# Three-way attention: the scaling of a unit's probabilities placed ahead of the next unit's readings in VectorE's order

## The edit

In the loop of `dve_nsa`, `post(u - 1)` is called ahead of the readings of unit u (and ahead of the part of the output projection that VectorE takes over), instead of behind them. For the last unit, after which there is nothing to read, the call stays where it was. No instruction is added or taken out, and the other engines' programs are the same.

```diff
@@ -2393,6 +2393,8 @@
                         back_cmp(hp - 1)
                     if u == NT:
                         eng.wait_ge(tab_rest, 32)
+                    if u:
+                        post(u - 1)
                     for o, (w, g) in enumerate(READ):
                         table = tab2[:, hp + 4 * g, :] if hp else early[:, 6 + g, :]
                         m = cw(i) if w == CMP else n
@@ -2412,7 +2414,7 @@
                     dve_head_out(eng, HG - 1)
                 if u - 2 in EARLY2_AT:
                     dve_early2(eng, EARLY2_AT.index(u - 2) + 1)
-                if 1 <= u <= NU:
+                if u == NU:
                     post(u - 1)
                 if u == 1:
                     dve_early2(eng, 0)
```

## The program it belongs to

```python
p_c = masked_softmax(s_c, valid_c)
o_c = jnp.einsum('bghtn,bgnd->bghtd', p_c, vc)
...
p_s = masked_softmax(s_s, (dist_s >= 0)[:, :, None])
o_s = jnp.einsum('bghtl,bgtld->bghtd', p_s, vs_g)
...
p_w = masked_softmax(s_w, valid_w)
o_w = jnp.einsum('bghtk,bgkd->bghtd', p_w, vw)
return gblk[..., 0:1] * o_c + gblk[..., 1:2] * o_s + gblk[..., 2:3] * o_w
```

## The kernel as it stood

| | |
|---|---|
| median of three runs | 3547.51 us (3544.27 to 3548.74) |
| profiled execution, its own time | 3551.97 us |
| its span | 3550.2 us |
| mean granted TensorE clock | 0.985 |
| TensorE busy | 3418.5 us (96%) |
| VectorE busy | 1625.4 us (46%) |
| ScalarE busy | 1270.6 us (36%) |
| GpSimd busy | 1369.8 us (39%) |

### Its profile

How to read it: one execution, slowest core, us unless ns; L and a number is a source line. 1 busy time by engine, 2 the same in 40 slices (tenths; PEclk the granted TensorE clock), 3 DMA queues, 4 the chain that set the end, 5 groups by cost and what they waited for, 6 DMA issues and landing times. The chain is left out here.

```text
span 3550.2 us, 48150 instructions
## 1 busy us (share of the span) xinstructions
PE 3418.5 (96%) x17664; PEld 2718.9 (77%) x17664; DVE 1625.4 (46%) x2836; ACT 1270.6 (36%) x2160; POOL 1369.8 (39%) x595
## 2 busy tenths in 40 slices
PE   8999999999999999999999999989999999899998
PEld 6888866688878888766788878757888787578886
DVE  4442444644245433353644255864331458743312
ACT  3222346422232223355322244463222444642223
POOL 3444222244434443322344433304444433034444
PEclk9999999999999999999999999999999999999999
DMA  5233321222222223211223232102332322012322
GB/s 179 96 97 97 112 66 40 68 95 95 95 90 95 95 95 124 78 60 36 83 95 98 95 122 73 67 19 77 95 100 92 124 84 73 14 65 95 100 94 96
DMA packets 86350, 308.32 MB, mean 87 GB/s; under 512 B 11157, under 2 KB 11669, under 8 KB 84798
## 3 DMA queue, kind: packets, MB, share of 16 engines
q1 hardware_dynamic: 86206, 306.37, 26.3%
HBM read 301.59 MB, written 4.74 MB: 86 GB/s over the span
## 5 line engine op out<-in xcount | busy, mean ns | idle before, releaser
L338 POOL TENSOR_TENSOR wL<-ring,wH 128x1024 fp32r<-128x1024 f32 x515 | 1260.2, 2447 | 2107.9 <-ACT wH L328 2053.0
L288 PE MATMUL bank<-hH,wH 128*128 128x512 f32 x2448 | 966.9, 395 | 11.1 <-DVE yT L977 4.8
L328 ACT ACTIVATE wH<-ring 128x1024 fp32r<-128x1024 f32 x523 | 549.3, 1050 | 1153.8 <-PE bank L290 975.4
L290 PE MATMUL bank<-hH,wL 128*128 128x512 f32 x2448 | 955.5, 390 | 0.0
L289 PE MATMUL bank<-hL,wH 128*128 128x512 f32 x2448 | 955.3, 390 | 0.0
L288 PEld LDWEIGHTS bank<-hH,wH 128*128 128x128 f32 x2448 | 461.0, 188 | 113.2 <-issue 6.1
L290 PEld LDWEIGHTS bank<-hH,wL 128*128 128x128 f32 x2448 | 460.8, 188 | 97.5
L289 PEld LDWEIGHTS bank<-hL,wH 128*128 128x128 f32 x2448 | 461.1, 188 | 94.1 <-issue 1.7
L288 PE MATMUL bank<-guH,wH 128*128 128x512 f32 (+1 forms) x1292 | 502.9, 389 | 2.3 <-ACT early L1373 1.4
L290 PE MATMUL bank<-guH,wL 128*128 128x512 f32 (+1 forms) x1292 | 496.3, 384 | 0.0
L289 PE MATMUL bank<-guL,wH 128*128 128x512 f32 (+1 forms) x1100 | 418.8, 381 | 0.0
(11 more groups left out here) (332 smaller groups left out, 3973.3 us busy)
## 6 DMA issues: line engine op xcount, KB each, us to landing
ring<-in_w SPq DMA_DIRECT2D x376, 512.0 KB, 3.6
ring<-in_down SPq DMA_DIRECT2D x96, 448.0 KB, 3.3
ring<-in_down SPq DMA_DIRECT2D x48, 512.0 KB, 3.7
ring<-in_next SPq DMA_DIRECT2D x16, 512.0 KB, 3.7
mix<-in_table SPq DMA_DIRECT2D x2, 2560.0 KB
mix<-spread SPq DMA_DIRECT2D x4, 768.0 KB, 6.3
mix<-row SPq DMA_DIRECT2D x1, 2560.0 KB
spread<-mix SPq DMA_DIRECT2D x1, 2560.0 KB, 7.8
```

The lines of the kernel that those rows point to most:

```text
L288: eng.matmul(out, a, hi, start=first, stop=False)
L290: return eng.matmul(out, b, hi, start=False, stop=last)
L328: eng.activation(parts_of(n, per)[0][:, 0:width], ring[:, n % NSLOT, 0:width], ACT.Copy).then_inc(w_hi, 1)
L338: eng.tensor_tensor(l[:, 0:width], ring[:, n % NSLOT, 0:width], h[:, 0:width], ALU.subtract).then_inc(w_lo, 1)
```

## Timing with the edit

The kernel now needs 0.79% more time.

The changed kernel takes 3576.78 us (median of four runs, 3576.24 to 3577.23), against 3547.87 us (3544.27 to 3548.74) for the kernel before in the runs beside it: 28.9 us more, a ratio of 1.0079 with a 95% interval of 1.0067 to 1.0091.

The account below looks back on a forecast made before the run. TensorE was taken to bound the kernel in the three-way attention of the second block's two layers. Late transposes 17 us, lower clock 7 and first four units 6 summed to 30 us, giving 3577 us, range 3560 to 3592.

Parts of the forecast that it names:

- The gap: At units 6 and 10 of two layers, the transposes begin 4.3 us late behind the new chain; 17 us in all.
- The clock: TensorE's new gap of some 5 us lowers its clock; 1.7 us each, 7 us in all.
- The first four units: In each layer's first four units, where the chain is shorter, 3 us a layer is lost, 6 us.
- Nothing lost at unit 14: At unit 14 no scores follow, so the moved scaling costs nothing there.
- The other side: Chain hides behind TensorE's other work; 6.8 us of scaling waits go in both layers, giving 3534 us; faster 0.10.

## Looking back

### Why the prediction was right

**The forecast and the outcome.** 3577 us was forecast from 3547.5 us; the kernel took 3576.8 us, 28.9 us (ratio 1.0079) more than the kernel before.

**The main cause.** Each of the 16 units of a layer goes through TensorE's scores, VectorE's readings of them, ScalarE's exponentials, VectorE's scaling and TensorE's transposes; after four units TensorE multiplies by the values. With the scaling ahead of the readings, exponentials, scaling, readings, scores and transposes of neighbouring units form one chain. At most units behind the first four TensorE has other work to do meanwhile. It has none at units 6 and 10 of each layer: their exponentials begin only when the product with the values before them has ended, TensorE has by then used up its other work, and next in its program stand the scores, which need the readings. It stands idle there for 3.65 and 4.6 us in the second layer. Moving the scaling at these four places alone, of 30, made the kernel 24.6 us slower; putting it back at these four alone took 14.9 of the 28.9 us away; and leaving VectorE's order as changed at the four alone, but giving TensorE the ready transposes and projection tile ahead of the scores, brought 24.6 down to 10.0 us. The two figures for the four places, 24.6 and 14.9, differ for the most part because the places overlap with their neighbours: once TensorE is on time at units 6 and 10, it waits 1.29 us for the readings behind the scaling of units 7 and 11, in both layers, and some 5.4 us go that way. That the late start of the exponentials is most of what makes the place costly is shown for unit 6: brought ahead of the product's taking over in the changed kernel, they cut TensorE's gap there from 3.65 to 0.73 us, and the kernel took 3570.18 us, 6.6 less than the changed one. At unit 10 the gap shrank only from 4.6 to 2.8 us, and the scaling there took 3.50 us instead of 1.40, beside an instruction of GpSimd.

**The gap, forecast as 4.3 us a place.** This is how much later the transposes of unit 6 or 10 would begin. It was built from the durations of the scaling (1.99 us), the readings (2.76 us) and the tail of the scores (0.6 us), laid end to end behind the last exponential. From the scores of unit 7 to the transposes of unit 6 the trace shows 9.67 us instead of 5.29, and for unit 10 10.62 (3094.41 to 3105.03) instead of 6.23 (3074.63 to 3080.86): 4.4 us at either. The parts came out as forecast too: at unit 6 the scaling took 1.98 us from the last exponential on, the readings went on for 2.68 us more, and the transposes followed 0.78 us behind them. Busy times of whole engines could not have told this. VectorE is busy 46% of the span in both kernels.

**The clock, forecast as 1.7 us a place.** TensorE's new idle gap was to lower its clock and so lengthen the work behind it. The direction was right, the size too high. The granted clock of the changed kernel around unit 10 of the second layer, by stretches (us, busy us and instructions of each engine, PEclk, DMA share, GB/s):

```profile
3094.40:3097.90 3.50, 3.50 (x22) 2.07 (x20) 0.69 (x1) 3.38 (x11) 1.21 (x1) 1.00 0.00 0
3097.90:3102.50 4.60, 0.07 (x1) 0.00 (x0) 2.82 (x14) 2.94 (x9) 1.15 (x1) 0.81 0.37 118
3102.50:3105.00 2.50, 2.44 (x12) 1.98 (x12) 1.75 (x6) 2.50 (x11) 0.00 (x0) 0.50 0.00 0
3105.00:3106.20 1.20, 1.20 (x7) 1.18 (x7) 0.36 (x2) 0.98 (x4) 0.00 (x0) 0.50 0.00 0
3106.20:3109.70 3.50, 3.50 (x15) 2.82 (x14) 2.82 (x17) 0.74 (x2) 0.00 (x0) 0.81 0.02 5
```

TensorE is idle from 3097.9 us on (0.07 us busy in 4.6), and the clock falls within that gap from 1.00 to 0.50, the lower of its two levels, 1.2 instead of 2.4 GHz. It is back before the projection's tile ends. But part of the slow time is spent on scores that are held up by the readings anyway; it is the transposes and the first matmuls of the tile that pay. From the first to the second transposes it is 4.64 us (3105.03 to 3109.67) instead of 3.85 (3080.86 to 3084.71), 0.8 us; at unit 6 it is 4.85 (3073.95 to 3078.80) instead of 3.85 (3055.09 to 3058.94), 1.0 us. So this term of 7 us measured some 3.6. It was sized by the stretch at the lower clock after another gap, where the matmuls of a projection tile followed (0.43 us a piece instead of 0.23); it should have counted only work that was not waiting. The Trainium skill, "TensorE: Matmul & The Clock Gate", section "What's actually happening", has just these two states of the clock gate, half and full rate; the stretches here agree (0.50 and 1.00, and 0.81 where one holds both).

**The first four units, forecast as 3 us a layer.** From the first scores to the first product with the values the two traces give 4.3 and 1.7 us more, 6.0 together, as forecast; the 3 us were a guess without a sum, so the size is luck. That the moved scaling there is the cause is shown: in the three kernels with the scaling ahead in the first units, this stretch takes 79.0 to 80.1 us in both layers together; in the three with it behind, 73.0 to 73.3 us.

**Nothing lost at unit 14, nothing made up later.** No scores follow there, so the readings of unit 15 may come late. From the third product with the values to the last it takes 24.4 us in either kernel and either layer, so the delay from units 6 and 10 is still there at the end.

**The other side, 3534 us.** It rested on TensorE's waits for the scaling going away, with the chain hidden behind its other work. The waits did shrink, in the second layer from 6.8 to 2.7 us. But the same edit raised the waits for the readings from 4.0 to 15.7 us, so the gain was real and smaller than the price. A gain that the forecast left out lies here too. In the kernel before, the transposes of unit 4 wait 1.73 us for their scaling just ahead of the first product with the values, and in one of the two layers this product then ran for the most part at the lower clock (granted 0.56 from 2315.0 to 2318.8 us, against 1.00 for the same product in the other layer). First layer of the kernel before, and the same matmul in its second layer:

```profile
2314.21 0.92 PE L2208 MATMUL bank<-mats,mix 128*128 128x128 f32 x4 [1.73 <-DVE mix L2374]
...
2316.47 0.85 PE L2227 MATMUL bank<-mix 128*64 128x384 f32 x1
...
3044.94 0.49 PE L2227 MATMUL bank<-mix 128*64 128x384 f32 x1
```

That cost 1.7 us there. All three traced kernels with the scaling behind in the first units show it in one layer, and none of the three with the scaling ahead, where the wait is gone.

**What the sum hid.** The terms gave 30 us, the medians 28.9 us, the attention of the two traces 25.8 us. Of these four gaps of 4.4 are 17.6, the clock 3.6 and the first units 6.0; the 1.7 us of the first product go off, which makes 25.5. The closeness of 3577 to 3576.8 is partly luck: the clock was put 3 us too high, the 1.7 us were not seen, and the medians differ by 3 us more than the traces. The kernel before ran about 4 us above its median in the execution that was traced; where these 4 us lie no run shows.

### What to carry to other kernels

Before reordering an engine that isn't the bottleneck, write down the chain that the new order makes across engines, end to end, and lay it beside the busiest engine's program at each place of the loop: it costs only where that engine has nothing else at the head of its queue, and that can be a few iterations of many. If an engine must wait for such a chain, put ready work ahead of the waiting instruction: here an edit of TensorE's order alone took 14.5 us off a loss of 24.6. Losses of neighbouring places overlap, so undoing one place can give back less than it costs alone: here 14.9 us for the four places, against 24.6.

### What the runs showed of the hardware

A scaling on VectorE that ran beside an instruction of GpSimd took about as long as GpSimd's instruction, in two cases. In the kernel that brought the exponentials of units 6 and 10 forward, four scalings of 128x384 took 3.50 us while a 2.56 us subtraction of GpSimd (128x1024) ran, instead of 1.40 us, in both layers; that is 2.1 us more. That kernel moved the scaling of unit 10 into GpSimd's instruction and lost there most of what it had gained. The longest single scaling in it took 2512 ns, close to the GpSimd instruction's 2.56 us, where one of this size takes some 0.41 us otherwise. The longest of the changed kernel, 1306 ns, is a second case: a scaling of 128x128, whose shortest takes 274 ns, beside a 1.34 us instruction of GpSimd (at 2285.49 us). Minimum, median and maximum of L2374, of the kernel with the exponentials early and of the changed kernel:

```profile
L2374 DVE TENSOR_SCALAR mix<-mix x128: 272/411/2512, 2285.4 to 3131.5; 128x128 f32<-128x128 f32 x32, 128x256 f32<-128x256 f32 x32, 128x384 f32<-128x384 f32 x32, 128x512 f32<-128x512 f32 x32
...
L2374 DVE TENSOR_SCALAR mix<-mix x128: 274/412/1306, 2284.9 to 3139.1; 128x128 f32<-128x128 f32 x32, 128x256 f32<-128x256 f32 x32, 128x384 f32<-128x384 f32 x32, 128x512 f32<-128x512 f32 x32
```

The Trainium skill, "SBUF — State Buffer", section "SBUF: two separate sides", says that VectorE in some of its modes and GpSimd share a pair of ports as an exclusive lock, held for the whole instruction, and that the other blocks fully. The 2512 and 1306 ns agree with that; that the lock is the cause was not tried by itself.
